# A hybrid decode layer: S5's rotations on GpSimd, two passes over one input, and multiplied ones at the start

**Profiler page.** How to read it: one execution, slowest core, us unless ns; L and a number is a source line. 1 busy time by engine, 2 the same in 40 slices (tenths; PEclk the granted TensorE clock), 3 DMA queues, 4 the chain that set the end, 5 groups by cost and what they waited for, 6 DMA issues and landing times.

```text
span 1734.3 us, 33324 instructions
## 1 busy us (share of the span) xinstructions
PE 1698.5 (98%) x13818; PEld 1646.7 (95%) x13818; DVE 1057.2 (61%) x1281; ACT 796.3 (46%) x893; POOL 39.3 (2%) x79
## 2 busy tenths in 40 slices
PE   7999999999999999999999999999999999999995
PEld 6999989899999999999999999999999999999995
DVE  7788888666657545455587775444444444454655
ACT  5554544466545444444454554444344444333433
POOL 5000000000010000000000000000000000000000
PEclk9999999999999999999999999999999999999998
DMA  7565567776657977666555556555555555555551
GB/s 237 162 195 158 155 189 235 249 218 207 222 152 230 292 246 243 183 183 182 174 180 185 174 177 185 179 181 181 181 181 178 179 178 181 181 181 171 189 178 73
DMA packets 309126, 329.75 MB, mean 190 GB/s; under 512 B 12175, under 2 KB 289939, under 8 KB 308756
## 3 DMA queue, kind: packets, MB, share of 16 engines
q1 hardware_dynamic: 307612, 326.59, 61.0%
q10 hardware_dynamic: 1400, 1.54, 0.3%
HBM read 322.31 MB, written 5.77 MB: 189 GB/s over the span
## 4 chain that ended last, share of the span: by engine, by line
PE 95%; DVE 2%; DMA 1%; ACT 1%; issue 0%; SPq 0%; ACTq 0%; DVEq 0%
PE ps L717 15%; PE ps L1074 15%; PE ps L1075 15%; PE ps L1073 15%; PE ps L718 15%; PE ps L719 15%; PE ps L807 1%; PE ps L787 1%; PE ps L946 1%; DVE w_split L1544 0%; PE ps L766 0%; DMA w_in_ring<-in_w_in 0%; PE ps L755 0%; PE ps L740 0%; PE ps L733 0%
## 5 line engine op out<-in xcount | busy, mean ns | idle before, releaser
L2235 DVE TENSOR_TENSOR w_lo<-w_raw,w_hi 128x1024 fp32r<-128x1024 f32 x264 | 322.7, 1225 | 325.1 <-ACT w_hi L1432 322.4
L717 PE MATMUL ps<-xh,w_split 128*128 128x264 f32 x1680 | 484.0, 288 | 13.8 <-DVE w_split L1544 13.8
L1544 DVE TENSOR_TENSOR w_split<-w_in_ring,w_split 128x1024 fp32r<-128x1024 f32 x276 | 337.2, 1225 | 261.6 <-ACT w_split L1135 252.0
L1432 ACT ACTIVATE w_hi<-w_raw 128x1024 fp32r<-128x1024 f32 x264 | 279.3, 1060 | 438.6 <-PE ps L1075 433.8
L718 PE MATMUL ps<-xl,w_split 128*128 128x264 f32 x1680 | 478.9, 285 | 0.0
L719 PE MATMUL ps<-xh,w_split 128*128 128x264 f32 x1680 | 477.4, 284 | 0.0
L1135 ACT ACTIVATE w_split<-w_in_ring 128x1024 fp32r<-128x1024 f32 x276 | 291.1, 1059 | 359.8 <-DMA w_in_ring<-in_w_in 268.2
L717 PEld LDWEIGHTS ps<-xh,w_split 128*128 128x128 f32 x1680 | 316.9, 189 | 37.1 <-issue 26.1
L1074 PE MATMUL ps<-x1l,w_hi 128*128 128x264 f32 x1152 | 327.7, 285 | 0.0
L1075 PE MATMUL ps<-x1h,w_lo 128*128 128x264 f32 x1152 | 327.0, 284 | 0.0
L1073 PE MATMUL ps<-x1h,w_hi 128*128 128x264 f32 x1152 | 326.0, 283 | 0.0
(11 more groups left out here) (461 smaller groups left out, 2017.6 us busy)
## 6 DMA issues: line engine op xcount, KB each, us to landing
w_in_ring<-in_w_in SPq DMA_DIRECT2D x210, 512.0 KB, 3.7
w_raw<-in_w_ffn_up SPq DMA_DIRECT2D x176, 512.0 KB, 4.5
w_raw<-in_w_ffn_down SPq DMA_DIRECT2D x88, 512.0 KB, 3.4
kv<-in_cache_k SPq DMA_DIRECT2D x64, 258.0 KB, 3.8
w_in_ring<-in_w_branch SPq DMA_DIRECT2D x32, 512.0 KB, 3.5
kv<-in_cache_v SPq DMA_DIRECT2D x64, 256.0 KB, 3.6
w_in_ring<-in_w_out SPq DMA_DIRECT2D x32, 512.0 KB, 3.4
x_t<-in_x SPq DMA_DIRECT2D x8, 264.0 KB, 5.2
```

Of the source, the lines that this page charges most:

```text
L717: nc.tensor.matmul(out, w_split[:, slot, 0, c], right_h[:, k, :], start=first, stop=False)
L1432: A_(w_hi[:, n % RING2, :], raw[:, n % RING2, :], ACT.Copy).then_inc(sem("hi2"), 1)
L1544: V.tensor_tensor(w_split[:, slot, 1, :], w_in_ring[:, slot, 1, :], w_split[:, slot, 0, :], ALU.subtract).then_inc(sem("lo_done"), 1)
L2235: V.tensor_tensor(w_lo[:, n % RING2, :], raw[:, n % RING2, :], w_hi[:, n % RING2, :], ALU.subtract).then_inc(sem("lo2"), 1)
```

**Starting point.**

- time, median of 3 runs (lowest to highest): 1737.17 us (1736.35 to 1739.03)
- the profiled execution: its own time / its span: 1736.06 / 1734.3 us
- TensorE matmul, busy: 1698.5 us, 98% of the span
- VectorE, busy: 1057.2 us, 61%
- ScalarE, busy: 796.3 us, 46%
- GpSimd, busy: 39.3 us, 2%
- chain of waits, by engine: PE 95%, DVE 2%, DMA 1%, ACT 1%
- DMA mean over the span: 190 GB/s

**Task.**

```
z = x @ w_in                      # x: 264 x 2048; z is split into the inputs of four mixers and of the gates
o_a = forgetting attention(fq, fk, fv, logf)
o_b = s5_mixer(su)                # below
o_c = hgrn2_mixer(...);  o_d = gmlp_mixer(gelu(gu), gelu(gv))
merged = sum over k of sigmoid(gt_k) * (o_k @ w_branch_k)
x = layer_norm(ALPHA * x + merged @ w_out)
x = layer_norm(ALPHA * x + (silu(x @ w_gate) * (x @ w_up)) @ w_down)

# s5_mixer: a diagonal complex recurrence for each of 32 groups of 64 states
mag = exp(lr * dt);  a = mag * (cos(li * dt) + i sin(li * dt))
bb = (a - 1) / lambda * b         # a block-diagonal input matrix
h_t = a * h_(t-1) + bb @ u_t;  y = Re(c @ h) + d * u;  out = gelu(y) * sigmoid(gelu(y) @ w_glu + b_glu)
```

**Patch.** The chunks of passes 0 and 1 alternate, so that both use one quarter of the input before the next. SyncE's order of the first loads, and the counts of chunks at which the engines do S5's first work, follow from that. GpSimd makes the two rotations and the first two angles, which VectorE made; it fills `ones` first of all and the other constants later. TensorE multiplies `ones` by `ones` six times before the first chunk, into a bank that nothing reads. ScalarE makes S5's first table after chunk 14 and the second after chunk 17. VectorE's work on S5's parameters has more chunks in between, and the block-diagonal B uses another scratch tile.

```diff
-CHUNKS = [(p, kc) for p, item in enumerate(PASSES) for kc in range(item[3])]
+CHUNKS = [(p, kc) for kc in range(4) for p in range(2)]
+CHUNKS += [(p, kc) for p, item in enumerate(PASSES) if p >= 2 for kc in range(item[3])]
...
@@ SyncE
-            if q % 2 == 1:
-                load_chunk(FIRST + q // 2)
+            for n in ((), (1, 2), (), (3, 4), (), (5,), (), ())[q]:
+                load_chunk(n)
...
@@ GpSimd
+        then(pool.memset(ones[:, :], 1.0))
+        tell(pool, "ones_ready", 1)
         pool.wait_ge(sem("s5_loaded"), 16)
         exp_(S(9), S(2), S(10), S(11))
...
         tell(pool, "d_turns", 1)
-        steps.do(pool.memset(ident[:, :], 0.0))
         steps.do(pool.memset(bd[:, :, :, :, :], 0.0))
-        steps.then(pool.memset(ones[:, :], 1.0))
+        steps.then(pool.iota(iota16[:, :], [[1, 16]], base=0, channel_multiplier=0,
+                             allow_small_or_imprecise_dtypes=True))
+        tell(pool, "bd_zero", 1)
+        pool.wait_ge(sem("x_split"), 6)
+        wide = rnd[:, 0, :].rearrange("p (i a) -> p i a", a=16)
+        for rot, factor in ((rot_b, 1.0), (rot_a, 16.0)):
+            turns = rnd[:, 1, 0:S5_TILES]
+            then(pool.tensor_scalar(turns, lam_t[:, 1, :], factor, None, ALU.mult))
+            then(pool.tensor_scalar(wide[:, :, 0], turns, ROUND, ROUND, ALU.add, ALU.subtract))
+            then(pool.tensor_tensor(turns, turns, wide[:, :, 0], ALU.subtract))
+            then(pool.tensor_tensor(rot[:, :, :], iota16[:, :].unsqueeze(1).to_broadcast([P, S5_TILES, 16]),
+                                    turns.unsqueeze(2).to_broadcast([P, S5_TILES, 16]), ALU.mult))
+            then(pool.tensor_scalar(wide, rot[:, :, :], ROUND, ROUND, ALU.add, ALU.subtract))
+            then(pool.tensor_tensor(rot[:, :, :], rot[:, :, :], wide, ALU.subtract))
+        steps.then(pool.memset(ident[:, :], 0.0))
...
         tell(pool, "ident_ready")
+        def s5_angle(b):
+            two = slice(2 * b, 2 * b + 2)
+            then(pool.tensor_tensor(tab[:, :, :].rearrange("p t (a b) -> p t a b", b=16),
+                                    rot_a[:, two, :].unsqueeze(3).to_broadcast([P, 2, 16, 16]),
+                                    rot_b[:, two, :].unsqueeze(2).to_broadcast([P, 2, 16, 16]), ALU.add))
+            then(pool.tensor_scalar(rnd[:, :, :], tab[:, :, :], ROUND, ROUND, ALU.add, ALU.subtract))
+            then(pool.tensor_tensor(tab[:, :, :], tab[:, :, :], rnd[:, :, :], ALU.subtract))
+            tell(pool, "p_angle", 1)
+        s5_angle(0)
...
         steps.tell("consts_ready")
+        pool.wait_ge(*told("a_table", 1))
+        s5_angle(1)
...
@@ TensorE
-        until(9)
+        pe.wait_ge(*told("ones_ready", 1))
+        for _ in range(6):
+            nc.tensor.matmul(PS[:, 7, :].rearrange("p (a t) -> p a t", a=4), ones[:, :],
+                             ones[:, :].unsqueeze(1).to_broadcast([P, 4, P]), start=True, stop=True)
+        until(11)
         pe.wait_ge(*told("ident_ready", 1))
         pe.wait_ge(*told("s5_bd", 1))
...
-        until(12)
+        until(13)
         projected(pe, "su")
         pe.wait_ge(*told("s5_bt_ready", 1))
...
@@ ScalarE
-            weights(q + 1)
-        weights(6)
+            weights(2 * q + 2 if q < 3 else 7)
         act.wait_ge(*told("d_turns", 1))
...
-            act.wait_ge(*told("d_angle", b + 1))
+            act.wait_ge(*(told("p_angle", b + 1) if b < 2 else told("d_angle", b - 1)))
...
-        weights(12)
+        weights(14)
+        s5_table(0)
+        weights(15)
         for r in range(2):
             copied("s5_bt", r, bt[:, r, :, :].rearrange("p q c -> p (q c)"), PS[:, 4 + r, :])
         tell(act, "s5_bt_ready", 1)
-        s5_table(0)
-        weights(14)
-        s5_table(1)
-        weights(16)
+        weights(17)
         copied("s5_bus", 0, ...
+        s5_table(1)
         weights(18)
...
@@ VectorE
-        for q in range(8):
-            ...
-            if q % 2 == 1:
-                more()
+        for q in range(3):
+            x_low(2 * q)
+            x_low(2 * q + 1)
+            more(2)
...
             for c in (1.0 / 720, 1.0 / 120, 1.0 / 24, 1.0 / 6, 0.5, 1.0):
                 then(V.scalar_tensor_tensor(dst, dst, c, r, ALU.add, ALU.mult))
+                if c == 1.0 / 120:
+                    more()
...
         then(V.reciprocal(S(12), S(12)))
-        more()
+        x_low(6)
+        x_low(7)
         dve.wait_ge(*told("d_turns", 1))
...
         then(V.tensor_scalar(S(9), S(4), 1.0, None, ALU.subtract))
+        more()
...
-        dve.wait_ge(*told("consts_ready", 1))
+        dve.wait_ge(*told("bd_zero", 1))
         dve.wait_ge(sem("bn_loaded"), 16)
...
             steps.settle()
-        tell(dve, "s5_bd", 1)
-        more()
+            if r:
+                tell(dve, "s5_bd", 1)
+            more()
...
-        (the two rotations, as on GpSimd above, with more() after each)
-        s5_angle(0)
-        more()
-        s5_angle(1)
-        more()
+        dve.wait_ge(*told("consts_ready", 1))
         do(V.tensor_copy(pick[:, 0:DEC], ident[0:32 + DEC, 0:DEC]))
...
@@ VectorE, s5_step(b)
             dve.wait_ge(*told("a_table", b + 1))
+            if b == 0:
+                dve.wait_ge(*told("p_angle", 2))
```

More of the change, by code:

```diff
@@ L155 @@
     "act": said("""
-        a_sin s5_ct empty_s5_bt*2 s5_bt_ready a_table*2 empty_s5_bus bus_ready a_table g_sq g_rstd a_table
+        a_sin s5_ct a_table empty_s5_bt*2 s5_bt_ready empty_s5_bus bus_ready a_table*2 g_sq g_rstd a_table
         empty_g_tok*2 g_tokens a_table a_smp bh3_done h_vs_hi a_table a_lf empty_h_os h_os_tok a_table
@@ L161 @@
     "dve": said("""
[L162 to L171, removed]
@@ L172 @@
-        acc_q acc_all empty_l_mu empty_l_var variance z_gate hx_z x1_norm*2 z_gate x1_norm*2 hx_z x1_norm z_gate
-        x1_norm*2 hx_z x1_norm z_gate hx_z acc_d*4 empty_l_c centred*4 acc_q*3 centred acc_q*2 centred acc_q
-        centred acc_q acc_all centred empty_l_mu empty_l_var variance y_norm*5"""),
+        s5_bd s5_hs empty_s5_bu s5_h d_angle empty_g_mu g_cent empty_s5_bu empty_g_var g_rec s5_h d_angle g_vn
+        empty_s5_bu empty_s5_y:2 s5_h d_angle empty_g_mix empty_s5_bu empty_g_mix s5_h d_angle empty_g_ms
@@ new lines @@
+        g_mixed empty_h_vs h_vs_tok branch3 empty_h_vb*8 h_smp_done f_lf c_rows q_rows empty_s5_bu empty_s5_y:2
+        s5_h d_angle empty_s5_bu s5_h d_angle empty_s5_bu empty_s5_y:2 s5_h empty_s5_bu s5_h empty_s5_y:2 s5_yd
+        d_lf g_split d_dif*2 h_qe d_dif h_qe d_dif empty_k_logf empty_k_rows glu_done empty_h_att h_qe d_dif
+        qk_rows empty_h_att h_qe d_dif branch1 empty_h_att h_qe d_dif empty_f_new empty_h_att h_qe empty_h_att
+        h_qe d_dif empty_h_att*2 h_kd empty_h_att h_att_done empty_k_logf empty_k_rows empty_h_last h_last f_max
@@ new lines @@
+        empty_h_ms f_prob h_var empty_f_pn h_out branch2 cum_rows empty_f_s f_pmax f_prompt empty_f_o empty_f_s
+        f_pmax f_prompt empty_f_o empty_v_fold f_out branch0 acc_d*2 empty_l_c centred*3 acc_q*2 centred acc_q
+        centred acc_q centred acc_q centred acc_q*2 centred acc_q acc_all empty_l_mu empty_l_var variance z_gate
+        hx_z x1_norm*2 z_gate x1_norm*2 hx_z x1_norm z_gate x1_norm*2 hx_z x1_norm z_gate hx_z acc_d*4 empty_l_c
+        centred*4 acc_q*3 centred acc_q*2 centred acc_q centred acc_q acc_all centred empty_l_mu empty_l_var
@@ L175 @@
+        variance y_norm*5"""),
     "pool": said("""
-        d_turns ident_ready consts_ready mlp_ready ptt_zero cum_zero"""),
+        ones_ready d_turns bd_zero ident_ready p_angle consts_ready p_angle mlp_ready ptt_zero cum_zero"""),
 }
@@ L539, in load_at @@
             return at[u] - 3 if u < 2 else max(at[u] - 3, at[u - 2] + 6)
-        for n in range(FIRST + 4, END):
+        for n in range(FIRST + 5, END):
             load_chunk(n)
-            if n == FIRST + 4:
+            if n == FIRST + 5:
                 load(bn[:, :, :, :], A["s5_b"], "bn_loaded")
                 load(vecs[:, :, :], A["vecs"], "vecs_loaded")
-            if n == FIRST + 5:
+            if n == FIRST + 6:
                 load(ct[:, :, :, :], A["s5_c"], "ct_loaded")
-            if n == FIRST + 6:
+            if n == FIRST + 7:
                 load(h0[:, :, :, :], A["s5_h0"], "h0_loaded")
@@ L551, in _ @@
                 load(row[:, :], A["gmlp_row"], "row_loaded")
-            if n == FIRST + 7:
+            if n == FIRST + 8:
                 load(bf[:, :], A["fox_bf"], "bf_loaded")
@@ L640, in _ @@
         tell(pool, "ident_ready")
-        steps.do(pool.iota(iota16[:, :], [[1, 16]], base=0, channel_multiplier=0,
-                           allow_small_or_imprecise_dtypes=True))
+        def s5_angle(b):
[7 more added lines that the diff above has]
+        s5_angle(0)
         steps.do(pool.iota(level_mask[:, 0, :], [[1, P]], base=0, channel_multiplier=0))
@@ L1660, in more, with x_low @@
             weights(done[0] + count - 1)
-        for q in range(8):
+        def x_low(q):
```

(14 more changed lines are left out.)

**Outcome.** Change in run time: -0.46%.

| | before | after |
|---|---|---|
| time, median | 1737.17 us | 1729.06 us (1728.3 to 1730.46) |
| ratio, 95% interval | | 0.9954 (0.9944 to 0.9965) |
| the profiled execution: its own time / its span | 1736.06 / 1734.3 us | 1729.06 / 1727.2 us |
| GpSimd, busy | 39.3 us | 61.1 us |
| chain of waits, PE | 95% | 97% |

The kernel became faster by 8.1 us in the medians, 6.1 to 9.7 us by the interval, and by 7.1 us in the spans of the two traces. S5's first input product makes a good mark, since the matmuls ahead of it are the same but for the ones: it begins 6.9 us earlier. What follows adds 0.2 us; the gain was made in the first 55 us.

What follows compares the result with a forecast made beforehand. The prediction took TensorE, busy for 98% of the span, to bound the kernel. Its terms summed to 4.7 - 1.0 - 0.5 + 1.8 = 5.0 us, so 1737.2 - 5.0 = 1732.2 us, with a range of 1729.7 to 1735.2 us.

Steps and rivals of the forecast that it cites:

- The direction and the place: Faster by over 0.2% at a chance of 0.76; what the change touches lies in the first 60 us.
- the waits to go: First 60 us: four TensorE waits for low halves of weight chunks, 4.7 us in all, most expected to go.
- three reasons: Rotations and two angles on GpSimd, parameter work over more chunks, shared input quarters lasting twice as long: most of 4.7 us goes.
- The 1.0 us kept back for GpSimd and VectorE holding each other up: Where VectorE is late, GpSimd's added operations and VectorE's slow each other, leaving TensorE 1.0 us of waits.
- The way to the other side that the prediction named: After chunk 12: GpSimd's constants come late, TensorE stands still 4 us more, 1741 us; slower by over 0.2% had 0.04.
- The 0.5 us kept back for the copies of the transposed B: ScalarE's copies come behind an evacuation with a table load, estimated to cost TensorE a new 0.5 us.
- The wait for the first weights stays: Kernel start: TensorE's longest wait, 9.1 us for first input and weights, stays, as the same bytes load ahead of chunk 1.
- The warm clock, 1.8 us: First matmuls: about 18 ran at 0.22 instead of 0.12 us; ones multiplied ahead raise the clock, whole 1.8 us won.

**Why the prediction was wrong in its size.**

The kernel was forecast to gain 5.0 us, to 1732.2 us, and gained 8.1 us, to 1729.06 us, 0.6 us below the range. The direction and the place were right. What failed are terms of the sum: the waits to go were put at 4.7 us and were worth 5.8; 1.5 us were kept back for new waits of TensorE, and none came; the start was taken as unchanged and came 1.0 us later.

**The main cause.** Most of the gain, 5.8 us, is four waits of TensorE for low halves of weight chunks, 4.7 us and their restarts, which are gone; the finer spacing of VectorE's subtractions between S5's pieces took three of them away. The shortest, 0.24 us, was for chunk 2, whose rounding had waited 2.44 us for its load. The other three came from VectorE, as its timeline of the kernel before shows: a chunk takes TensorE 2.9 us (24 matmuls at 0.12 us), but the subtractions that ended these waits start 5.1, 4.6 and 4.9 us behind the ones before them. Between lie S5's parameters, B, and a wait of the second angle (L1732) for ScalarE's table.

```profile
24.99 1.23 DVE L1544 TENSOR_TENSOR w_split<-w_in_ring,w_split 128x1024 fp32r<-128x1024 f32 x1
...
30.10 1.23 DVE L1544 TENSOR_TENSOR w_split<-w_in_ring,w_split 128x1024 fp32r<-128x1024 f32 x1
...
34.74 1.22 DVE L1544 TENSOR_TENSOR w_split<-w_in_ring,w_split 128x1024 fp32r<-128x1024 f32 x1
...
43.96 1.23 DVE L1544 TENSOR_TENSOR w_split<-w_in_ring,w_split 128x1024 fp32r<-128x1024 f32 x1
46.84 0.69 DVE L1732 TENSOR_TENSOR tab<-rot_a,rot_b 128x512 f32<-128x512 f32 x1 [1.66 <-ACTq L239]
...
48.87 1.23 DVE L1544 TENSOR_TENSOR w_split<-w_in_ring,w_split 128x1024 fp32r<-128x1024 f32 x1
```

With the additional subtractions taken out of the changed kernel its time went back to 1737.48 us, with two new waits, 4.2 us together, and a fallen clock. With them alone put into the old kernel the three waits shrank to 0.18 and 0.65 us and the products behind chunk 12 began at 48.60 instead of 53.26 us, but ScalarE then held chunk 13 back for 6.00 us until VectorE had made the first angle, and the time was 1736.46 us. So the spacing takes the three waits away, but alone it shortens the time by nothing that the interval shows (0.9987 to 1.0007): ScalarE also has to come to the first table late enough to find its angle ready. In the changed kernel GpSimd's angle was done at 40.28 us, and ScalarE began the table at 41.16 us. That the later table is needed is argued; no run moved it alone.

What the shared input brings by itself stays open. With the old order of passes the changed kernel took 1735.3 us, but that run also lacked a subtraction that the old kernel makes ahead of the exponential of S5's parameters. There VectorE had four chunks subtracted, and a stretch of 5.6 us made TensorE wait 2.58 us. The changed kernel has six subtracted by then, and its stretch of 5.4 us costs nothing.

**The waits to go: right, and too small.** The prediction took 4.7 us from the idle times. A wait costs more than its idle time, as matmuls of 0.28 us overlap while they follow each other at 0.12 us: 0.2 to 0.3 us each, 1.1 us together. This term was mis-sized. Of its three reasons (rotations and angles on GpSimd, more chunks between the parameter work, an input for two passes) the first did little: with the rotations and first angles back on VectorE the kernel reached S5's first input product (behind chunk 14) 0.2 us earlier, after a start 0.4 us earlier.

**The 1.0 us kept back for GpSimd and VectorE holding each other up: not there.** They did: beside GpSimd's first angle an operation of 0.41 us took 1.28 and 1.50 us on VectorE. But no wait of TensorE came of it, as the additional subtractions kept the chunks ready: without them the operations for B took 5.5 us beside GpSimd instead of 3.4 us before, and a wait of 3.67 us followed. The Trainium skill, page "SBUF — State Buffer", section "SBUF: two separate sides", says that a VectorE operation with two SBUF inputs and a GpSimd operation that reads SBUF lock a common port pair, and the second waits for the first to end. The trace agrees for these two: both ended 0.28 us behind the end of GpSimd's operation beside them (36.23 after 35.95, 40.56 after 40.28 us). It doesn't show it for one of 0.82 us between them, which ended within an operation of GpSimd.

The way to the other side that the prediction named, constants from GpSimd that come late, didn't come about, by a margin of 0.3 us that is partly luck: GpSimd had filled them at 42.77 us, and VectorE came to them at 43.09 us.

**The 0.5 us kept back for the copies of the transposed B: not there.** The prediction counted ScalarE's table load, ahead of these copies, as time that TensorE would wait for; no row stood behind the 0.5 us. ScalarE's timeline after shows the load of 1.28 us done at 46.10 us, before the evacuation (`gv<-ps`) had its last matmul:

```profile
44.82 1.28 ACT L1183 ACT_TABLE_LOAD   x1
46.45 0.61 ACT L1183 ACTIVATE gv<-ps 128x528 f32<-128x528 f32 x1 [0.35 <-PE ps L749]
46.96 1.31 ACT L1244 ACTIVATE bt<-ps 128x512 f32<-128x512 f32 x2
```

The copies were done at 48.27 us, a microsecond ahead of the products that read them (49.27 us).

**The wait for the first weights stays: wrong by 1.0 us the other way.** Chunk 1 began at 10.08 instead of 9.10 us. ScalarE's rounding of its weights, before and then after:

```profile
6.62 1.06 ACT L1135 ACTIVATE w_split<-w_in_ring 128x1024 fp32r<-128x1024 f32 x1 [1.42 <-DMA w_in_ring<-in_w_in]
```

```profile
7.62 1.06 ACT L1170 ACTIVATE w_split<-w_in_ring 128x1024 fp32r<-128x1024 f32 x1 [2.50 <-DMA w_in_ring<-in_w_in]
```

The same bytes stand ahead of them, but chunk 2's load is issued right behind. In the four kernels with that order the rounding began at 7.17 to 7.67 us, in the three with the old order at 6.62 to 6.92 us. That the two loads share the DMA engines is argued from this; no run moved chunk 2's load alone.

**The warm clock, 1.8 us: right in kind.** Before, 18 matmuls ran at 0.22 us, 1.8 us lost; after, the first chunk runs at 0.12 us. Without the ones the changed kernel took 1.3 us more at S5's first product and 1.0 us in the medians.

In the trace: 5.8 + 1.8 - 1.0 = 6.6 of the 6.9 us by S5's first product; 0.3 us are not accounted for. The medians show 8.1, the two profiled executions 7.0 (1736.06 and 1729.06 us): that of before was 1.1 us quicker than its median. At the same mean granted clock, 0.996, eleven executions of the kernel before took 1736.1 to 1736.8 us and three of the changed kernel 1728.3 to 1729.1 us, 7.6 us between their medians. So about half a microsecond of the 8.1 is chance: which of its executions a median fell on.

**What each part is worth.** The parts don't add up, since each needs the others. The spacing: 7.4 us in the changed kernel's trace, with what GpSimd adds to B's time, 0.7 us alone in the old one, which its interval doesn't tell from nothing. Two passes on one input quarter: not measured by itself; going back to the old order cost 4.5 us in the trace and 6.2 us in the medians, with one early subtraction less than the old kernel. GpSimd's rotations: 0.4 to 0.8 us in the trace, at most the 1.9 us of the medians. The ones: 1.0 to 1.3 us.

**What to carry to other kernels.**

Where one engine feeds another between other work, ask how long the longest stretch between two feedings is, against the time of one piece, and how many pieces are ready when it begins: after the change two subtractions still start 5.4 us apart for chunks of 2.9 us, and cost nothing with six chunks ready; with four ready, 5.6 us brought a wait of 2.58 us. The sum of the moved work says little. Follow every engine in the feeding chain: a wait that goes at VectorE can come back at ScalarE, behind a table whose input is late. Count a wait of TensorE as its idle time and a restart, and look at the granted clock behind it, as the slow spacing can cost more than the wait: 2.4 us behind one of 1.32 us, with the spacing alone in the old kernel.

**What the runs showed of the hardware.**

The clock of TensorE fell after rather short waits, and not each time. After 1.93 us in the old kernel the spacing stayed at 0.12 us. After 2.58 us (old order of passes in the changed kernel) and 3.67 us (no additional subtractions) it was 0.22 us, with a granted clock of 0.65 and 0.50 in the stretch behind; 0.50 is 1.2 GHz and 1.00 is 2.4, and 0.65 a mean of both, as the spacing was back at 0.12 us within the stretch. After the wait of 2.0 us at 932 to 941 us it fell in two of seven traces. It stayed at 1.00 in the changed kernel and was 0.58 with the rotations on VectorE, a part that lies 870 us earlier; such a fall cost 1.5 us in either trace. And with the additional subtractions taken out, 1.80 us between ones and chunk 1 were followed by the fall only at 11.55 us, 1.4 us into the chunk:

```profile
11.43 0.29 PE L748 MATMUL ps<-xl,w_split 128*128 128x264 f32 x1
11.55 0.39 PE L749 MATMUL ps<-xh,w_split 128*128 128x264 f32 x1
11.74 0.42 PE L747 MATMUL ps<-xh,w_split 128*128 128x264 f32 x1
11.96 0.42 PE L748 MATMUL ps<-xl,w_split 128*128 128x264 f32 x1
```

The same six products of ones took 6.95, 7.20, 8.22 and 8.41 us in four kernels, starting at 1.13 us each time. The Trainium skill, page "TensorE: Matmul & The Clock Gate", section "What's actually happening", says that the gate knows only these two levels and that its monitor runs freely, without regard to the kernel's start; the spread from 6.95 to 8.41 us agrees. In the slow stretch at the old kernel's start (9.6 to 12.4 us) the granted clock reads 1.00 while the spacing is 0.22 us, the spacing that goes with 0.50 elsewhere: there the spacing is to be believed.
